# Order of the matmuls in the split dense products: half by half in place of pass by pass

**Trace summary.** One profiled execution on the slowest core, in us unless ns is written; L12 is line 12 of the kernel. 1 busy time (PEld: TensorE's weight loads), 2 busy tenths in 40 slices (PEclk: granted clock), 3 DMA queues, 4 the chain that ended last, 5 costly groups with the idle time before them and its releaser, 6 DMA issues.

```text
span 2526.4 us, 41150 instructions
## 1 busy us (share of the span) xinstructions
PE 2435.6 (96%) x18090; PEld 2343.1 (93%) x18090; DVE 1453.6 (58%) x2311; ACT 719.6 (28%) x1002; POOL 143.6 (6%) x217
## 2 busy tenths in 40 slices
PE   6999999999899999999999999999989999999996
PEld 6999999998788688999999999999968989999996
DVE  5767765583654536763564786677667455333333
ACT  3211121454333435111211521222255233111213
POOL 2000000100000002000000200000000011000001
PEclk9999999998999999999999999999989999999998
DMA  7445542222000122543343254343425122222221
GB/s 286 167 159 180 182 164 97 71 87 51 18 1 10 36 84 77 183 158 110 121 159 122 74 188 143 110 152 134 142 75 141 59 76 84 80 76 97 84 74 49
DMA packets 55729, 275.09 MB, mean 109 GB/s; under 512 B 7216, under 2 KB 16880, under 8 KB 32896
## 3 DMA queue, kind: packets, MB, share of 16 engines
q1 hardware_dynamic: 38304, 177.43, 20.2%
q0 software_dynamic: 16096, 92.39, 10.6%
q10 hardware_dynamic: 1152, 2.66, 0.3%
HBM read 259.13 MB, written 13.32 MB: 108 GB/s over the span
## 4 chain that ended last, share of the span: by engine, by line
PE 66%; DVE 5%; ACT 1%; issue 1%; DMA 0%; POOL 0%; SPq 0%; DVEq 0%; ACTq 0%
PE ps L274 50%; PE ps L281 4%; PE ps L498 2%; PE ps L481 2%; DVE x L600 1%; PE ps L1203 1%; PE ps L1212 1%; PE ps L1645 1%; PE ps L292 1%; DVE ln_rstd_tail L596 1%; PE ps L1668 1%; PE ps L1216 1%; PE ps L1644 0%; PE ps L2348 0%; DVE cm L1353 0%
## 5 line engine op out<-in xcount | busy, mean ns | idle before, releaser
L274 PE MATMUL ps<-u_hi,w_hi 128*128 128x288 f32 x3040 | 651.0, 296 | 1.5 <-DVE u_lo L1754 0.9
L274 PE MATMUL ps<-u_hi,w_lo 128*128 128x288 f32 x3040 | 649.0, 295 | 0.0
L274 PE MATMUL ps<-u_lo,w_hi 128*128 128x288 f32 x3040 | 648.8, 295 | 0.0
L266 DVE TENSOR_TENSOR w_lo<-w_raw,w_hi 128x2048 fp32r<-128x2048 f32 (+3 forms) x184 | 360.6, 1960 | 349.1 <-ACT w_hi L258 346.1
L258 ACT ACTIVATE w_hi<-w_raw 128x2048 fp32r<-128x2048 f32 (+3 forms) x184 | 303.4, 1649 | 884.8 <-DMA w_raw<-in_w_in 417.9
L274 PEld LDWEIGHTS ps<-u_hi,w_hi 128*128 128x128 f32 x3040 | 489.8, 189 | 6.6 <-issue 3.8
L274 PEld LDWEIGHTS ps<-u_hi,w_lo 128*128 128x128 f32 x3040 | 489.8, 189 | 0.0
L274 PEld LDWEIGHTS ps<-u_lo,w_hi 128*128 128x128 f32 x3040 | 489.6, 189 | 0.0
L622 DVE SCALAR_TENSOR_TENSOR ada_out<-ada_w,c_act 128x1024 f32<-128x1024 f32 x272 | 317.0, 1220 | 20.9 <-DMA ada_w<-in_w_ada 19.0
L274 PE MATMUL ps<-h_lo,w_hi 128*128 128x288 f32 x1392 | 292.4, 294 | 0.0
L274 PE MATMUL ps<-h_hi,w_hi 128*128 128x288 f32 x1296 | 279.8, 297 | 0.0
(11 more groups left out here) (386 smaller groups left out, 2564.3 us busy)
## 6 DMA issues: line engine op xcount, KB each, us to landing
w_raw<-in_w_in SPq DMA_DIRECT2D x88, 1024.0 KB, 4.8
ada_w<-in_w_ada POOLq DMA_DIRECT2D x64, 1024.0 KB, 5.0
w_raw<-in_w_out SPq DMA_DIRECT2D x32, 768.0 KB, 4.3
w_raw<-in_w_out SPq DMA_DIRECT2D x32, 640.0 KB, 3.9
w_raw<-in_w_mix_in SPq DMA_DIRECT2D x10, 1024.0 KB, 4.8
ada_w<-in_w_ada SPq DMA_DIRECT2D x8, 1024.0 KB, 20.3
output_matrices<-wm_new POOLq DMA_DIRECT2D x8, 576.0 KB, 3.5
wm<-output_matrices POOLq DMA_DIRECT2D x8, 576.0 KB, 4.4
```

Of the source, the lines that this page charges most:

```text
L266: dve.tensor_tensor(w_lo[:, g % NS, 0:WIDTH[g]], w_raw[:, g % NS, 0:WIDTH[g]], w_hi[:, g % NS, 0:WIDTH[g]].bitcast(F32), ALU.subtract).the ...
L274: m = pe.matmul(out[:, a, :], w, mv[:, a, :], start=start and n_ == 0, stop=stop and n_ == 2)
```

**Timings so far.**

| what | value |
|---|---|
| time, median of 3 executions | 2539.88 us (2519.0 to 2547.08) |
| span of the profiled execution | 2526.4 us |
| TensorE matmul (PE) | busy 2435.6 us, 96%, 18090 instructions |
| TensorE weight load (PEld) | busy 2343.1 us, 93%, 18090 instructions |
| matmuls of `three`, L274 (sum of its seven groups) | 13152 |
| VectorE (DVE) | busy 1453.6 us, 58% |
| ScalarE (ACT) | busy 719.6 us, 28% |
| mean granted TensorE clock | 0.987 |

**Task.**

```python
def swiglu(u, w_in, w_out):
    gate, up = jnp.split(u @ w_in, 2, axis=-1)
    return (jax.nn.silu(gate) * up) @ w_out

# for l in range(DEPTH): feed-forward, mixer, feed-forward, each as
h = swiglu(x * (1.0 + scale[:, 0]) + shift[:, 0], w_ff_in[l, 0], w_ff_out[l, 0])
x = layer_norm(DEEP_ALPHA * x + 0.5 * gate[:, 0] * h, ln_g[l, 0], ln_b[l, 0])
...
proj = u @ w_in                                                  # even mixer
out = jnp.concatenate([o_gdn, o_mla], axis=-1) @ w_out           # even mixer
out = (yg * jax.nn.sigmoid(yg @ w_glu)) @ w_out                  # S5 mixer
```

**Modification.** The two loops in `three` change places. Before, each pass goes over both token halves; after, each half goes through all three passes. The matmuls, their number, their operands, the start and stop flags of each bank and the semaphores stay the same.

```diff
     def three(pe, out, wh, wl, mh, ml, start, stop):
 
         m = None
-        for n_, (w, mv) in enumerate(((wh, mh), (wh, ml), (wl, mh))):
-            for a in range(2):
+        for a in range(2):
+            for n_, (w, mv) in enumerate(((wh, mh), (wh, ml), (wl, mh))):
                 m = pe.matmul(out[:, a, :], w, mv[:, a, :], start=start and n_ == 0, stop=stop and n_ == 2)
         return m
```

**Forecast.** TensorE was taken to bound the kernel where the change acts: 13152 matmuls at 132 to 133 ns before and the same after, 0 us removed, 13 us either way by rounding. Forecast 2538 us, range 2517 to 2556, 8 in 10.

**Outcome.** Slower: a run takes 0.62% more time than it did.

With the new order the kernel takes 2546.73 us (median of 15 executions, 2541.17 to 2554.56). The kernel before, now with 15 executions too, takes 2527.08 us (2519.0 to 2547.08). The ratio is 1.0062, with a 95% interval of 1.0041 to 1.0084: slower by 0.6%, where no change was forecast. The time lies inside the predicted range, but the effect is real and has a sign. A second thing stands in the same numbers: the kernel before scatters over 28 us, in clusters near 2519, 2526, 2536 and 2545 us; the kernel after does so over 13 us, at the upper end of those and a little above.

What follows compares the result with a forecast made beforehand.

Steps and rivals of the forecast that it cites:

- the predicted range: Whole kernel's time: 2517 to 2556 us, 8 times in 10, mostly the spread of the kernel before, 2519 to 2547 us.
- TensorE's spacing of starts is all that counts: Matmuls of `three`: costliest group waited only 1.5 us, so only the distance from one start to the next counts.
- The price of a matmul before: Six matmuls of `three` at 399.94 to 400.73 us: 0.79 us, 132 ns each, applied to 13152 matmuls.
- at most a nanosecond: Change per matmul in `three`: at most a nanosecond each, 13 us either way, by the rounding of the rows.
- The argument that the new order costs nothing: `three_half` already runs three passes of one half in one bank at 133 ns each, so 0 us change.
- The two suspects that were named and cleared: In `three`: three accumulations running in one bank, and the other sequence of weights; neither costs or saves anything visible.
- The feared fall of the granted clock: Clock falls to 0.8 for two more slices, 32 us together: 2570 us; slower by over 1% had chance 0.05.

**Why the prediction was wrong.**

The forecast was no change, 2538 us; the change made the kernel slower, 2546.73 us, ratio 1.0062 (1.0041 to 1.0084). The main cause: each of the four feed-forwards holds a stretch of 2616 matmuls that never wait, and it runs at 130.0 or at 133.3 ns a matmul in the order of before, and at 133.3 ns in all four in the order of after. In the profiled executions, 200 us of a feed-forward hold 1541 matmuls in two of the four of the kernel before and 1502 in the other two; the kernel after 1502 in all four. One feed-forward at the faster pace is worth 8.7 us. Over 15 executions each the mean times are 2531.5 and 2547.3 us, 15.8 us apart, which is 1.8 such feed-forwards. That the time fell inside the range and within 1% of before is no credit to the forecast: the range was wide, and 2538 us lies by the median of three executions (2539.88 us), where fifteen give 2527.08 us.

Point by point:

- That TensorE's spacing of starts is all that counts was right: nothing waited longer after the change (1.4 us for the costliest group, 1.5 before; TensorE without a matmul for 87.7 us, 90.8 before).
- The price of a matmul before, "a call of six matmuls takes 0.79 us, 132 ns each", is the step that failed. It was read in one stretch, at 400 us, and multiplied by all 13152 matmuls. The pace there is 133.3 ns, with one long distance of 140 ns in four, which six matmuls sample unevenly; at 1450 us the same line takes 0.78 us for six, and the pace is 130.0 ns. In the profiled execution the term should have been two paces, for two feed-forwards each, and a loss of 3.3 ns for each matmul of the faster ones and not "at most a nanosecond": counts over 50 us, 377 at 300 us and 387 at 2300 us, tell them apart, and six starts at two digits don't.
- The argument that the new order costs nothing because `three_half` (the helper for a single token half, already three passes in one bank) runs at 133 ns compared 133 ns in one order with the slower pace of the other. It did tell the pace of the new order (133.3 ns measured), so with the faster stretches in the sum it would have given the loss. It was also read in one half only: where that line runs unbroken it takes 131.7 ns in half 0 and 133.3 ns in half 1.
- The two suspects that were named and cleared, three accumulations in one bank and the other sequence of weights, are innocent indeed. With the weights in the new sequence but the halves alternating, the whole kernel kept the time of before (ratio 0.9985, 0.9958 to 1.0012), and short segments with nothing else running reached 130.0 ns with banks 0,0,0,1,1,1 and with one bank alone, each at one of 16 phases of entry against three of 16 with alternating banks.
- What matters, and was not thought of, is where consecutive moving tiles start. The halves start 288 words apart. With the second half's tile starting 256 words on instead (so that it multiplies tokens 256 to 543), both orders ran at 131.7 ns in all feed-forwards, and took 2529.1 us in the old order and 2527.0 us in the new: the change then costs nothing.
- The range was drawn from the scatter of before, 2519 to 2547 us, and took it for noise. Most of it fits signal: the clusters near 2519, 2526, 2536 and 2545 us lie about one feed-forward at the faster pace apart, 8.7 us. Of the kernel before only an execution with two (span 2526.4 us) was profiled; with the new order outside the feed-forwards alone, one with three took a span of 2519.7 us. With a single extra matmul at the entry of each feed-forward the old order ran at 133.3 ns in all four of the profiled execution and took 2544.6 to 2554.0 us, as slow and about as narrow as the new.
- The feared fall of the granted clock did not happen: 0.985 in the profiled execution after, 0.987 before, with three slices of 40 in the eights in both.

What stays open: why the starts of moving tiles matter inside TensorE or its read path, and what exactly at the entry chooses the pace. Small kernels reached 130.0 ns in some entries and not in others with the same lead-in, and the faster pace could not be forced in the whole kernel. Nor is it known why the mean time of the kernel before moved between 2530.5 and 2542.3 us from one set of measurements to the next; where the faster pace is rarer, the change must cost less than 0.6%. Single executions of the kernel before at 2506.9 and 2510.9 us would fit four feed-forwards at the faster pace, but none with four was profiled.

**What to carry to other kernels.**

Where a long run of matmuls bounds a kernel, count the starts over long windows in every stage before putting a price on one; a stretch of one line can have two paces, and clusters in the times of one kernel are a hint of that. Here the order of loops over the same matmuls was worth 0.6% only through the addresses of the moving tiles: with the halves starting 256 words apart in place of 288, both orders took one steady pace, 131.7 ns. That distance is no general rule, as with 256 columns it was slower (120.0 ns) than 288 words (116.7 to 118.8 ns), but the starts of moving tiles are worth a trial where a kernel's time scatters or an innocent change of order costs. The faster of two paces is no property to rely on if an extra matmul can lose it.

**What the runs showed of the hardware.**

- A back-to-back float32r matmul of 128x128 by 288 columns with a weight load each started every 130.0, 131.7 or 133.3 ns on average in most of the orders tried, at the 2.4 GHz level (granted clock 1.00); other distances between the moving tiles gave 132.2 to 132.8 and 136.7 ns. Which it is changed with the starts of the moving tiles and with the entry; one and the same weight tile throughout gave the same two paces, 130.0 and 133.3 ns, as different ones.
- The Trainium skill, page "TensorE: Matmul & The Clock Gate", section "Back-to-back issue gap", gives the isolated warm gap as N / 2.4 + 2.5 ns; by that formula 288 columns would take an estimated 122.5 ns. The section itself gives the formula for an isolated matmul and says that it misses the spacing in a stream with a weight load for each. That is so here: the traces show 130.0 to 133.3 ns in float32r with a load for each, 7.5 to 10.8 ns above it.
- A pace once taken was held for some 340 us (2616 matmuls), across the blocks of a feed-forward and under DMA shares of 0.24 to 0.51, until matmuls of another line came in between.
- With the halves 256 words apart, from the start of the tile, other sizes were as regular at all eight phases: 256 columns each 120.0 ns, 320 columns each 146.7 ns. With 256 columns, starts at 0 and 288 took 116.7 to 118.8 ns.
